# Order of the state copies and weight roundings, place of three norm loads, and spread of the adaLN tiles in a two-layer diffusion block

## The edit

In the last round, `copy_states(5)` stands between ScalarE's two roundings instead of behind both, and VectorE's last 5-tap convolution stands ahead of `gating_low(1)`. The loads of h and of the gating's norm (three, about 2.1 MB written) go from ScalarE's queue, behind `copy_states(7)`, to SyncE's queue: the three behind the unit z3, that of h behind gu3. Of the 80 adaLN tiles, the rounds of X take 31 instead of 35, the stretch of v 8 instead of 0, h1 19 instead of 21, h2 10 instead of 7, and the place behind the Conformer's norm 0 instead of 5; 4 beside z and 8 beside the output projection stay.

```diff
-MODS_X = [(0, 0, 1, 1, 0, 1)] + [(1, 1, 1, 0, 1, 1)] * 6 + [(0, 0, 1, 0, 0, 1)]
-ADA_SMALL = sum(sum(m) for m in MODS_X)
+MODS_X = [(0, 0, 0, 0, 0, 1), (0, 0, 1, 0, 1, 1)] + [(1, 1, 1, 0, 1, 1)] * 5 + [(0, 0, 1, 0, 0, 1)]
+
+MODS_V = 8
+MODS_H2 = 10
+MODS_H1 = N_ADA - N_ADA0 - sum(sum(m) for m in MODS_X) - MODS_V - KT // 2 - KT - MODS_H2
+ADA_SMALL = sum(sum(m) for m in MODS_X) + MODS_V
...
+                elif (kind, m) == ("z", 3):
+                    sp.wait_ge(S["y_done"], KT)
+                    sp.dma_start(sgln.rearrange("p a n -> p (a n)"), sgln_d.partition_broadcast(P)).then_inc(S["sg_loaded"], 16)
+                    sp.dma_start(sgb.rearrange("p k c -> p (k c)"), sgb_d.partition_broadcast(P)).then_inc(S["sg_loaded"], 16)
+                    sp.dma_start(sgw.rearrange("p g q -> p (g q)"), sgw_d).then_inc(S["sg_loaded"], 16)
+                elif (kind, m) == ("gu", 3):
+                    sp.wait_ge(S["w_ready"], KT)
+                    sp.dma_start(h, xT[:, :, H2:H2 + WIN]).then_inc(S["h_loaded"], 16)
...
                 if m == KT - 1:
                     gating_high(0)
-                    gating_high(1)
                 if m >= 2:
                     copy_states(m - 2)
+                if m == KT - 1:
+                    gating_high(1)
...
             copy_states(KT - 1)
-            act.wait_ge(S["w_ready"], KT)
-            act.dma_start(h, xT[:, :, H2:H2 + WIN]).then_inc(S["h_loaded"], 16)
-            act.wait_ge(S["y_done"], KT)
-            act.dma_start(sgln.rearrange("p a n -> p (a n)"), sgln_d.partition_broadcast(P)).then_inc(S["sg_loaded"], 16)
-            act.dma_start(sgb.rearrange("p k c -> p (k c)"), sgb_d.partition_broadcast(P)).then_inc(S["sg_loaded"], 16)
-            act.dma_start(sgw.rearrange("p g q -> p (g q)"), sgw_d).then_inc(S["sg_loaded"], 16)
             take_v(3)
...
                 if m == KT - 1:
                     gating_low(0)
-                    gating_low(1)
+                    modulations(1)
                 modulations(next(some))
                 convolve(4 + m, lambda: modulations(next(some)))
+                if m == KT - 1:
+                    gating_low(1)
...
             gating_low(2)
+            modulations(1)
             weigh_tiles(KT - 1)
             whole_window()
             outputs(KT - 2)
             gating_low(3)
+            modulations(3)
             outputs(KT - 1)
+            modulations(1)
 
             for q in range(2):
+                if q:
+                    modulations(2)
...
-                    modulations(1 if m % 3 else 0)
+                    modulations((m + 1) * MODS_H1 // HT - m * MODS_H1 // HT)
...
                 if m < KT - 1:
-                    modulations(1)
+                    modulations((m + 1) * MODS_H2 // (KT - 1) - m * MODS_H2 // (KT - 1))
                 if m == KT - 2:
-                    ada_bias(48, N_ADA - KT)
+                    ada_bias(48, N_ADA)
...
             h_norm(1, 0, WIN, 3)
-            modulations(5)
-            ada_bias(N_ADA - KT, N_ADA)
```

## The program it belongs to

```python
h, hc = x, ctx
for i in range(2):
    # adaLN: 6 x 1024 outputs for the token stream, and as many for the context
    sh1, sc1, g1, sh2, sc2, g2 = split(silu(c) @ ada_w[i] + ada_b[i], 6)
    u = rmsnorm(h, norm_mix_g[i]) * (1 + sc1) + sh1
    if i == 0:                                  # hybrid mixer
        z, xbc, dt, uv = split(u @ w_in)
        xbc = silu(dwconv5(xbc)); xs, B, C = split(xbc)
        y = ssd_bidirectional(xs, softplus(dt + bias), -exp(a_log), B, C, states of ctx) + D * xs
        y = grouped_rmsnorm(y * silu(z))
        gate_u, v = split(gelu(uv))
        s = einsum('gqk,bnkgc->bnqgc', sg_w, layernorm(v)) + sg_b
        mix = concat([y, gate_u * s]) @ w_out
    else:                                       # Conformer convolution module
        a = u @ w_pw1 + b_pw1
        a = dwconv31(a[..., :1024] * sigmoid(a[..., 1024:]))
        mix = silu(layernorm(a)) @ w_pw2 + b_pw2
    h = h + g1 * mix
    h = h + g2 * (relu((rmsnorm(h, norm_mlp_g[i]) * (1 + sc2) + sh2) @ w1[i]) ** 2 @ w2[i])
return rmsnorm(h, final_norm_g)
```

## The kernel as it stood

| | |
|---|---|
| median of 3 runs | 751.1 us (750.46 to 751.27) |
| profiled execution | 750.98 us, span of its slowest core 749.2 us |
| spans of the 8 cores | 732.6 to 749.2 us |
| mean granted TensorE clock of the slowest core | 0.967 |
| busy in the span: PE, DVE, ACT | 684.1, 464.3, 338.0 us |

### One profiled run, no edit

The page is one execution under the profiler, slowest core; times in us unless marked ns, Lnnn a source line. Parts: engine busy times, 40 slices in busy tenths (PEclk is TensorE's granted clock), DMA queues, the critical chain, the costliest instruction groups (busy, mean ns, idle before and its releaser), DMA issues.

```text
span 749.2 us, 12445 instructions; the slowest of 8 cores (732.6 to 749.2 us)
## 1 busy us (share of the span) xinstructions
PE 684.1 (91%) x4371; PEld 613.2 (82%) x4371; DVE 464.3 (62%) x847; ACT 338.0 (45%) x591; POOL 56.2 (8%) x92
## 2 busy tenths in 40 slices
PE   0599999989999979989998999799989978899996
PEld 0255579879998879989998999799989978788885
DVE  2553989888889887237434443332146994588885
ACT  4545566666555657115102111392020015578772
POOL 0000000111111100010010111110000000022000
PEclk9989999999999989999999999999999997999999
DMA  8993011756665545699998999999957502899970
GB/s 238 320 331 141 29 22 44 186 153 174 164 177 167 166 159 167 186 303 341 314 329 304 319 339 340 336 326 347 342 223 245 198 1 76 311 313 332 353 300 28
DMA packets 34796, 171.28 MB, mean 229 GB/s; under 512 B 3728, under 2 KB 7984, under 8 KB 21168
## 3 DMA queue, kind: packets, MB, share of 16 engines
q1 hardware_dynamic: 21696, 125.66, 51.2%
q0 software_dynamic: 11520, 41.95, 17.3%
q10 hardware_dynamic: 1520, 2.89, 1.3%
HBM read 169.93 MB, written 0.54 MB: 228 GB/s over the span
## 4 chain that ended last, share of the span: by engine, by line
PE 56%; DMA 15%; DVE 13%; issue 10%; ACT 3%; SPq 1%; DVEq 0%; ACTq 0%; POOLq 0%
PE PS L813 9%; PE PS L832 6%; DMA ring<-units 6%; PE PS L845 6%; DMA prod<-ada 5%; PE PS L776 5%; PE PS L724 4%; PE PS L707 4%; DMA adar<-ada 4%; DVE arena L1438 3%; PE PS L576 3%; PE PS L800 3%; DVE wtt L1674 2%; PE PS L560 2%; PE PS L915 2%
## 5 line engine op out<-in xcount | busy, mean ns | idle before, releaser
L1284 DVE SCALAR_TENSOR_TENSOR adar<-adar,csil 128x1024 f32<-128x1024 f32 x62 | 75.5, 1220 | 35.8 <-DMA adar<-ada 35.6
L591 PE MATMUL PS<-u_low,ring_parts 128*128 128x450 f32 x192 | 70.3, 366 | 0.0
L1438 DVE SCALAR_TENSOR_TENSOR arena<-arena,few_s 128x1152 f32<-128x1152 f32 (+1 forms) x88 | 69.4, 849 | 0.8 <-DVE arena L1438 0.2
L1612 DVE SCALAR_TENSOR_TENSOR sm<-PS,mod,sm 128x158 f32<-128x158 f32 (+1 forms) x32 | 11.2, 364 | 86.2 <-PE PS L813 48.9
L494 POOL DMA_DIRECT2D adar<-ada x62 | 32.9, 531 | 406.8 <-DVE adar L1284 310.5
L813 PE MATMUL PS<-big,ring 128*128 128x158 f32 x384 | 54.1, 303 | 4.1 <-ACT zt L1225 4.1
L813 PEld LDWEIGHTS PS<-big,ring 128*128 128x128 f32 x384 | 53.6, 194 | 4.3 <-issue 4.3
L1706 DVE TENSOR_TENSOR w_lo<-ring,w_hi 128x2048 fp32r<-128x2048 f32 x20 | 45.8, 2292 | 12.0 <-ACT w_hi L1208 11.9
L1208 ACT ACTIVATE w_hi<-ring 128x2048 fp32r<-128x2048 f32 x20 | 38.4, 1920 | 17.8 <-PE PS L832 6.6
L1193 ACT ACTIVATE wd<-sm 128x158 f32<-128x158 f32 (+1 forms) x32 | 9.3, 318 | 81.9 <-DVE sm L1612 81.9
L1225 ACT ACTIVATE zt<-PS 128x158 f32<-128x158 f32 x32 | 9.5, 303 | 67.3 <-PE PS L800 38.9
(11 more groups left out here) (306 smaller groups left out, 1554.0 us busy)
## 6 DMA issues: line engine op xcount, KB each, us to landing
ring<-units SPq DMA_DIRECT2D x77, 1024.0 KB, 9.5
adar<-ada POOLq DMA_DIRECT2D x62, 512.0 KB, 5.9
big<-units SPq DMA_DIRECT2D x28, 1024.0 KB, 9.0
prod<-ada POOLq DMA_DIRECT2D x18, 512.0 KB, 15.5
big<-xT SPq DMA_DIRECT2D x8, 675.0 KB, 12.7
ring<-units SPq DMA_DIRECT2D x8, 512.0 KB, 5.1
abc<-acsD SPq DMA_DIRECT2D x8, 316.0 KB, 5.2
prod<-wb SPq DMA_DIRECT2D x2, 512.0 KB, 26.4
```

Source lines behind the costliest of these rows:

```text
L591: pe.matmul(PS[:, b, 0:SEG], w_high[:, k, :], low, start=False, stop=False)
L1284: dve.scalar_tensor_tensor(out=w, in0=w, scalar=1.0, in1=csil[:, :], op0=ALU.mult, op1=ALU.mult, accum_out=mod[:, t:t + 1]).then_inc(S["ad ...
L1438: ins = dve.scalar_tensor_tensor(out=dst, in0=src, scalar=w, in1=dst, op0=ALU.mult, op1=ALU.add)
```

## A guess before measuring

TensorE was taken to bound the kernel nearly everywhere from 115 to 640 us, leaving only idle gaps to win: 751.1 - 4.2 - 3 - 3 - 1 + 1.5 = 741.4 us, 8 times in 10 between 737 and 747 us.

## On the chip

The kernel now needs 0.75% more time.

The changed kernel takes 756.0 us (median of six runs) against 750.8 us before: a ratio of 1.0075 with a 95% interval of 1.0049 to 1.0101, where 741.4 us had been forecast. Some executions of every kernel here run slower, with a lower granted clock on the cores of one die (one of these six, at 766.8 us, and two of four in one experiment); they are left out of the ratios. The profiled execution, at 760.0 us, spans 758.4 us on its slowest core, at a mean clock of 0.961; the eight cores span 744.9 to 758.4 us, where before they spanned 732.6 to 749.2 us.

A forecast was written before the change was run, and what follows sets the result against it.

The forecast's parts named there:

- The wait of 2.1 us for a unit in z: In z, TensorE's 2.1 us wait for a unit shrinks by about 1 us, as norm loads no longer run ahead.
- "About 4.2 of the 4.7 us" for the state copy: Last X round: with the copy ahead of ScalarE's second rounding, about 4.2 of TensorE's 4.7 us wait are won.
- "About 3 us" in the early rounds of X: TensorE waits 4.3 us for weighed tiles behind VectorE's adaLN tiles; four tiles leave two rounds, winning about 3 us.
- "About 3 us" at the end of h1: TensorE waits 4.1 us for the last ReLUs, behind late adaLN tiles; two tiles fewer win about 3 us.
- The five tiles behind the Conformer's norm cost nothing: Behind the Conformer's norm, five adaLN tiles cost nothing, since VectorE idles 3.06 us after them.
- The saturated DMA gives back 1.5 us: From 328 to 478 us DMA is about 97% busy; earlier start and norm loads there give back 1.5 us.
- The rival in the forecast: Saturated DMA swallows the earlier start; v's eight tiles delay VectorE and z's gating: about 752 us; slower given 0.05.

## Looking back

### Why the prediction was wrong

The main cause is the place of the three norm loads (2.1 MB). Put behind the unit z3 in SyncE's queue, they are issued at 318 us instead of 309 us (slowest cores) and stand ahead of the first unit of gu, which then takes 28.5 us to land; TensorE waits 11 to 14 us for units in z and gu on every core, where it had waited 0 to 2 us. With only these loads moved in the old kernel, its time rises to 1.0132 of what it was on the same chip, about 10 us. With the three loads put back in the changed kernel, the ratio to the kernel before is 0.992 instead of 1.0075, about 11.6 us less (9.3 us, if the 1.0044 of a repetition on another chip is taken).

The forecast was faster by 9.4 us; measured was slower by 5.2 us. Where it went, by TensorE's stages: us as means over the eight cores of one profiled execution each, every stage from the last product of the one before it (X from its first product). The last two columns are from another chip than the first two.

| | before | changed | norm loads put back | and the tile behind the first rest moved |
|---|---|---|---|---|
| rounds of X | 161.4 | 155.9 | 156.4 | 156.2 |
| v | 57.0 | 61.0 | 60.7 | 53.2 |
| z and gu | 38.3 | 52.2 | 42.3 | 43.2 |
| h2, with the wait at the end of h1 | 74.2 | 70.3 | 70.8 | 72.1 |

In the changed kernel these four stages add up to 8.5 us more, and the mean span of the cores rose by 8.4 us. Step by step:

- **"The wait of 2.1 us for a unit in z goes in part, about 1 us, as the norm loads no longer run ahead of it": wrong, and this step failed worst.** It asked only whom the loads leave, and not whom they now stand before. They left z2 and z3, and came to stand before the units of gu. The forecast did say that the saturated DMA has the norm loads in it, and took 1.5 us for that; 13.8 us were waited on the slowest core. They had cost little where they were: over 300 to 309 us the DMA engines were 0.22 busy, and SyncE had no unit to issue until TensorE left a slot at 317 us. Issued earlier in that same queue, behind z1 and ahead of z2, the loads again did little harm (ratio 0.9902 against 0.992 on ScalarE's queue).
- **"About 4.2 of the 4.7 us" for the state copy: the mechanism was right, but a second effect of the same edit was left out.** The wait for the copy is gone. But the edit also puts an adaLN tile behind the first rest (VectorE's subtraction for the first unit of v), which the forecast passed over. The tile is held in one of two buffers, and its load, issued at 258.7 us when the buffer came free, is used at 268.6 us; VectorE stood idle 5.6 us, the last convolution and the second rest were late, and TensorE waited 6.6 us for that rest. So v took 4.0 us more than before. With the tile behind the second rest instead, in a kernel whose loads were put back, TensorE's wait in v fell from 7.5 to 1.1 us and the kernel's time by 8.1 us; v then took 3.8 us less than before the change, near the 4.2 us of the forecast.
- **"About 3 us" in the early rounds of X: right in kind, too small.** TensorE's wait for weighed tiles fell from 4.3 to 0.8 us on the slowest cores. The rounds took 5.5 us less, of which the wait explains some 3 us. Core 6 was granted a clock of 0.98 before the change in the 20 us with the gap and 0.94 in the 20 us behind it; after, it is 1.00 all through the rounds. That the clock gave the rest is read from these rows and was not tested.
- **"About 3 us" at the end of h1: right.** That wait, 4.1 us on the slowest core, is gone on every core with 19 tiles in h1, in the changed kernel and in all its variants. With 21 tiles and the loads moved alone it was 2.6 to 5.6 us, though h1 started late there too; so the tiles in h1, fewer and spread otherwise, removed the wait, and not the later start.
- **The five tiles behind the Conformer's norm cost nothing: right.** At the Conformer's first products TensorE waited for VectorE neither before nor after; from the second group of the Conformer's products to its mean, core 6 took 50.9 us in both.
- **The saturated DMA gives back 1.5 us: too small, even without the two faults.** With the loads put back and the tile moved, z and gu took 43.2 us, 4.9 us more than before the change. TensorE waited up to 3.6 us there for units, and up to 3.7 us for the gating of z, for which VectorE was late behind adaLN tiles whose loads had not landed. How much of the 4.9 us is each one's was not tested.

Measured against the kernel before, the change without its two faults takes 0.981 of the time (14.3 us less), with the tile behind the first rest 0.992, and with the norm loads behind z3 as well 1.0075. That these steps lead to the measured 5.2 us lies in how they are formed and confirms nothing; the norm loads moved alone do, with their 10 us. The 14.3 us are more than the 9.4 us forecast, and the stages do not add up to them: the mean span fell by 4.6 us between the first column and the last, but by 10.2 us against the kernel before on the last one's own chip, of which there is no profile.

The rival in the forecast, that the DMA swallows the earlier start and v's tiles hold back VectorE so that the gating of z is late, gave 752 us; slower was given a chance of 5%. Its time is near, but by another path: in the changed kernel TensorE waited at most 0.6 us for that gating (1.1 us in the repetition). With the loads put back it is there, at up to 2.2 us, and up to 4.2 us with the loads behind z1. Not tried apart: the load of h behind gu3, the order of copy and rounding without any tile near it, and the tiles in h2.

### What to carry to other kernels

A load moved off one queue's path goes onto another's: for each place, ask what the DMA engines do at that moment, and which transfer stands next in line behind it. Here the good place for 2 MB that had to land was the stretch in which the units' queue waits for a buffer to come free, in either queue. And small work that is put between two steps of a chain can cost its load's arrival and not its 1.2 us: with two buffers, look up when the last use freed the buffer.

### What the runs showed of the hardware

The same three loads at the same late time (318 us) gave a TensorE wait of 4.8 to 8.5 us in pieces from a queue of their own, and of 11 to 15 us, nearly in one piece, from the queue of the units. There, on core 3, they and the unit behind them landed in the order of issue, at about 337, 342, 345 and 350 us. The Trainium skill, in "DMA: Bandwidth & Descriptors", section "Queues, rings and completion order", says that each DMA engine takes descriptors of one ring in order and goes round robin between the queue rows that have work; by that rule the units wait behind all 2.1 MB in one queue and only share with them in two, and the traces agree.

A long wait cost more than itself. In the changed kernel's stage z and gu, these stretches of TensorE on core 3 (length, busy, granted clock, DMA share, GB/s) begin with products behind an earlier idle time of 3 us (a mean clock of 0.72). Then comes the long wait, from 339.9 to 350.5 us. The clock is at 1.2 GHz (0.50) towards its end and for the first 5 us of work behind it, while the products took 472 ns instead of the stage's median of 297:

```profile
334.00:340.00 6.00, 5.86 (x32) 0.72 1.00 344
340.00:346.00 6.00, 0.00 (x0) 0.89 0.97 278
346.00:349.00 3.00, 0.00 (x0) 0.50 1.03 343
349.00:352.00 3.00, 1.51 (x6) 0.50 1.03 363
352.00:355.00 3.00, 3.00 (x14) 0.52 0.98 335
355.00:358.00 3.00, 3.00 (x25) 1.00 0.98 371
```

```profile
350.49 3.76 PE L736 MATMUL PS<-arena,ring 128*128 128x158 f32 x13 [10.63 <-DMA ring<-units]
```

Thirteen products took 3.76 us; at 3.0 us for 25 of them, as in the last stretch, they take 1.6 us, so the slow clock added about 2.2 us to a wait of 10.6 us.
